# Latent attention: the gate projection as 128-feature tiles between the heads

## The diff under test

`mla_gate` is cut. Its first tile of 128 features (`mla_gate0`) runs between `mla_cq` and `q_up`, in bank 3, with the latent transposes around it. The other seven (`mla_gate1`) run in the heads of pairs 0 to 6, in bank 7: each head has two pieces of six products, one after the query transposes and one after the key transposes. The silu of the seven is made of a tanh on ScalarE and two operations on GpSimd. Query transposes, key transposes and values now share bank 6, so that the values wait until ScalarE has brought out the next keys. The loops over pairs are unrolled. The latents' own squares, roundings and transposes run in a shorter stretch, between `mla_cq` and `q_up`. The normed input is kept at another place, with no other effect.

```diff
-        Linear("mla_gate", w_in, 8, columns(672, 1696), False, H0, items("h_mla")),
+        Linear("mla_gate0", w_in, 8, columns(672, 800), False, H0, items("h_mla"), by_tile=True),
         Linear("q_up", ...),
         Linear("kv_up", ...),
+        Linear("mla_gate1", w_in, 8, [(800, 896)], False, H0, items("h_mla"), by_tile=True),
...
-        linear("mla_gate", late={4: latents(0, 4), 6: latents(4, 5)})
-        pe.wait_ge(S("src_ready"), source(first_item["latent"] + 4))
+        linear("mla_cq", 0, second={4: latents(0, 2)})
+        mla_gate_tile(lin["mla_gate0"], 0, 3, 0, 5)
+        latents(2, 5)()
+        mla_gate_tile(lin["mla_gate0"], 0, 3, 5, KD)
         linear("q_up")
...
+        def mla_gate_tile(L, j, bank, a, b):
+            r = L.load0 + j
+            if a == 0:
+                pe.wait_ge(S("lo_ready"), r + 1)
+                if j:
+                    pe.wait_ge(S("mla_gate1_read"), j)
+            wh, wl = slab(w_hi[r % 2], L, KD, P), slab(w_lo[r % 2], L, KD, P)
+            for k in range(a, b):
+                mm = three(ps[bank][:, :], wh[:, k, :], wl[:, k, :], *L.acts[k], k == 0, k == KD - 1)
+            if b == KD:
+                mm.then_inc(S("ring_used"), 1)
...
         def mla_values(h, pair, first):
...
+            pe.wait_ge(S("kT_ok"), min(h + 3, HEADS))
...
-        def mla_pair(i, first=False, last=False):
...
+        def mla_step(h, s, i):
+            first, last = h == 0, h == HEADS - 1
+            mla_scores(h, s, first)
...
+            if not last:
+                mla_q(h + 1, 1 - s)
+            if i < PAIRS - 1:
+                mla_gate_tile(lin["mla_gate1"], i, 7, 4 * s, 4 * s + 2)
+            if not last:
+                mla_k(h + 1, 1 - s)
+            if i < PAIRS - 1:
+                mla_gate_tile(lin["mla_gate1"], i, 7, 4 * s + 2, 4 * s + 4)
             if not first:
-                mla_values(a - 1, i - 1, False)
...
+                mla_values(h - 1, (h - 1) // 2, h == 1)
+            mla_probs_T(h, first)
...
-        mla_pair(0, first=True)
-        with pe.Fori(1, PAIRS - 1) as i:
-            mla_pair(i)
-        mla_pair(PAIRS - 1, last=True)
+        for h in range(HEADS):
+            mla_step(h, h % 2, h // 2)
...
+        split_to(lin["q_up"].load0)
+        act.wait_ge(S("mla_cq_read"), 8)
+        latent_squares((0, 1))
+        latents(2, 4)
+        latent_squares((2, 3))
+        latents(4, 5)
+        split_to(lin["q_up"].load0 + 1)
+        act.wait_ge(S("mla_gate0_read"), 1)
+        act.activation(sgm[0][:, :], sgm[0][:, :], ACT.Silu).then_inc(S("sg_ready"), 1)
         act.wait_ge(S("lat_ok"), 1)
...
+        def mla_silu(j):
+            pool.wait_ge(S("mla_tanh"), j)
+            link(pool.tensor_scalar(tmp[1][:, :], tmp[1][:, :], 1.0, None, ALU.add))
+            pool.tensor_tensor(sgm[j % 2][:, :], tmp[1][:, :], sgm[j % 2][:, :], ALU.mult).then_inc(S("sg_ready"), 1)
```

More of the change, by code:

```diff
@@ L80, in __init__ @@
         self.n = len(groups)
-        self.lpg = (kt + 1) // 2
+        self.lpg = groups[0][1] // P if by_tile else (kt + 1) // 2
 class Chain:
@@ L183, in build @@
     pTh, pTl = put("pTh", [P, 2, T], 52, F32R), put("pTl", [P, 2, T], 56, F32R)
-    pe_out = [put("pe_out0", [P, KD, T], 0, of=base), put("pe_out1", [P, KD, T], 32)]
-    h0h, h0l = put("h0h", [P, KD, T], 44, F32R), put("h0l", [P, KD, T], 60, F32R)
+    pe_out = [put("pe_out0", [P, KD, T], 0, of=SG), put("pe_out1", [P, KD, T], 32)]
     pTh0, pTl0 = put("pTh0", [P, 2, T], 36, F32R), put("pTl0", [P, 2, T], 40, F32R)
@@ L195, in build @@
     prT = put("prT", [P, TRI], 5)
-    lat_sq = put("lat_sq", [P, MB, 672], 4)
+    lat_sq = put("lat_sq", [P, MB, 672], 56)
     sq_tok = put("sq_tok", [P, MB, 4 * QK], 4, of=SGM)
@@ L307, in build @@
     CQ = [(cqh[:, k, :], cql[:, k, :]) for k in range(5)]
-    H0 = [(h0h[:, k, :], h0l[:, k, :]) for k in range(KD)]
+    H0 = A0
     OM = [(o_m[:, k, 0:T], o_m[:, k, T:2 * T]) for k in range(KD)]
@@ L374, in build @@
                "gate1": ("g_read", 0), "g_v": ("g_read", 8), "g_u": ("g_read", 24), "g_g": ("g_read", 40)}
+    bank_free = {"mla_gate0": [("mla_cq_read", 4), ("src_ready", source(first_item["latent"] + 4))], "mla_gate1": [("mla_gate1_read", 7)] * 2}
     group_read = []
@@ L381, in build @@
             group_read.append((L.read, L.read0 + 4 * (g + 1)))
[L382 to L385, removed]
+            if L.by_tile:
+                for c in range(c0, c0 + w, P):
+                    loads.append((L, 0, L.kt, c, P))
+            else:
+                for k0 in range(0, L.kt, 2):
                     loads.append((L, k0, min(2, L.kt - k0), c0, w))
         n_groups += L.n
+        if L.name in bank_free:
+            group_read[L.group0:] = bank_free[L.name]
+            n_groups = len(group_read)
     LOOPED = ("g_g",)
@@ L394, in lat_bank @@
     def lat_bank(k):
-        return 4 * (lin["q_up"].group0 % 2) + k % 4
+        return (1, 2, 4, 5, 6)[k]
     def end_load(name):
@@ L522, in group @@
                         pe.wait_ge(S("x_new"), 4 + n + 1)
+                    if L.name == "q_up" and g == k == 0 and n == 3:
+                        pe.wait_ge(S("mla_gate0_read"), 1)
                     mm = products(k, n)
@@ L597, in _ @@
         pe.wait_ge(S("ones_ok"), 2)
-        linear("mla_cq", 0)
         def latents(first, last):
             def do():
-                G = lin["q_up"].group0
-                pe.wait_ge(S(group_read[G - 2][0]), group_read[G - 2][1])
+                pe.wait_ge(S("mla_cq_read"), 8 if first else 4)
                 for k in range(first, last):
-                    if k == 4:
-                        pe.wait_ge(S("src_ready"), source(first_item["latent"]))
                     for m in range(MB):
@@ L612, in latents, with to_T @@
             return do
-        linear("mla_gate", late={4: latents(0, 4), 6: latents(4, 5)})
-        pe.wait_ge(S("src_ready"), source(first_item["latent"] + 4))
+        def mla_gate_tile(L, j, bank, a, b):
[13 more added lines that the diff above has]
+        mla_gate_tile(lin["mla_gate0"], 0, 3, 5, KD)
         linear("q_up")
-        def to_T(s, ring, sem, bank=7):
+        def to_T(s, ring, sem, bank=6):
             for m in range(MB):
@@ L627, in mla_q @@
             pe.wait_ge(S("kT_ok"), h)
+            if h > 2:
+                pe.wait_ge(S("o_read"), h - 2)
             to_T(s, q_ring, "qT_done")
@@ L667, in mla_values @@
             t.then_inc(S("o_done"), 1)
-        def mla_pair(i, first=False, last=False):
-            a, b = 2 * i, 2 * i + 1
-            mla_scores(a, 0, first)
+        def mla_step(h, s, i):
+            first, last = h == 0, h == HEADS - 1
+            mla_scores(h, s, first)
             if first:
                 pe.wait_ge(S(group_read[G + 3][0]), group_read[G + 3][1])
-            mla_q(b, 1)
-            if not first:
-                mla_values(a - 1, i - 1, False)
[L677 to L685, removed]
+            if not last:
[6 more added lines that the diff above has]
+                mla_gate_tile(lin["mla_gate1"], i, 7, 4 * s + 2, 4 * s + 4)
+            if not first:
+                mla_values(h - 1, (h - 1) // 2, h == 1)
+            mla_probs_T(h, first)
         G = lin["kv_up"].group0
@@ L1152, in sin_cos, with latents, latent_squares @@
             act.activation(cos_t[:, :, :], turns, ACT.Sin).then_inc(S("sin_ok"), 1)
[L1154 to L1158, removed]
+        def latents(a, b):
+            for s in items("latent", a, b):
+                hi(s)
+        linear("mla_cq", extra=[nothing] * 3 + [the_masks, sin_cos, nothing, lambda: latents(0, 2)], near=True)
+        def latent_squares(rows):
+            for m in rows:
                 for (a, b), to in (((0, Q_LORA), lat_ss[:, m:m + 1]), ((Q_LORA, Q_LORA + KV_LORA), lat_ss[:, MB + m:MB + m + 1]),
@@ L1201, in _, with head_T @@
         linear("q_up", q_read)
-        def head_T(h, s, sem, to, g, ok, bank=7):
+        def head_T(h, s, sem, to, g, ok, bank=6):
             act.wait_ge(S(sem), h + 1)
@@ L1237, in o_hi, with mla_tanh, mla_pair @@
             act.activation(chunk(buf, pair), t[:, :], ACT.Copy).then_inc(S("act_hi"), 1)
-        def mla_pair(i, first=False, last=False):
+        def mla_tanh(j):
+            act.wait_ge(S("mla_gate1_read"), j)
+            act.wait_ge(S("sg_ready"), j)
+            act.activation(tmp[1][:, :], sgm[j % 2][:, :], ACT.Tanh).then_inc(S("mla_tanh"), 1)
+        def mla_pair(i):
             a, b = 2 * i, 2 * i + 1
+            first, last = i == 0, i == PAIRS - 1
             probs(a, 0, first, lambda: head_T(b, 1, "qT_done", qT, "q", "qT_ok"))
             head_T(b, 1, "kT_done", kT, "k", "kT_ok")
+            if not last:
+                split_to(lin["mla_gate1"].load0 + i + 1)
             if not first:
+                mla_tanh(i)
                 act.wait_ge(S("o_done"), a)
-            kv = kv_tok[:, i:i + 1, :, :] if isinstance(i, int) else kv_tok[:, bass.ds(i, 1), :, :]
```

(60 more changed lines are left out.)

## What the kernel has to compute

```python
def mla_layer(x, ...):
    h = rmsnorm(x, ln_g)
    proj = h @ w_in                      # 1024 -> 384 + 256 + 32 + 1024
    c_q, c_kv, k_rope, gate = jnp.split(proj, [384, 640, 672], axis=-1)
    q = (rmsnorm(c_q, q_norm_g) @ w_q_up).reshape(B, S, 16, 96)
    kv = (rmsnorm(c_kv, kv_norm_g) @ w_kv_up).reshape(B, S, 16, 128)
    ...                                  # head norms, rope on 32 of 96 features
    o = causal_softmax_attention(q, k, v)
    o = o.reshape(B, S, 1024) * jax.nn.silu(gate)
    return x + o @ w_out
```

## Where the time went without the edit

| what | value |
|---|---|
| time before, median of 3 | 1353.39 us (1350.48 to 1353.78) |
| the profiled execution's own time | 1351.43 us |
| its span in the trace | 1349.6 us |
| TensorE (PE) busy | 1317.7 us, 98% |
| VectorE (DVE) busy | 751.0 us, 56% |
| ScalarE (ACT) busy | 622.7 us, 46% |
| GpSimd (POOL) busy | 282.0 us, 21% |
| granted TensorE clock, share of full | 0.9 or more in all 40 slices |
| in 200 to 220 us, inside the heads: PE, DVE, ACT busy | 19.77, 17.10, 13.79 of 20 us |
| in 100 to 120 us, inside `mla_gate` and after: PE, DVE, ACT busy | 19.98, 9.21, 9.92 of 20 us |

### One profiled run, no edit

How to read it: one execution, slowest core, us unless ns; L and a number is a source line. 1 busy time by engine, 2 the same in 40 slices (tenths; PEclk the granted TensorE clock), 3 DMA queues, 4 the chain that set the end, 5 groups by cost and what they waited for, 6 DMA issues and landing times. The chain is left out here.

```text
span 1349.6 us, 18281 instructions
## 1 busy us (share of the span) xinstructions
PE 1317.7 (98%) x6494; PEld 1095.5 (81%) x6494; DVE 751.0 (56%) x1236; ACT 622.7 (46%) x1108; POOL 282.0 (21%) x343
## 2 busy tenths in 40 slices
PE   7999999999999999999999999999999999999997
PEld 6989777788888888888888878888888888878876
DVE  5445688833753235798444643336467237578734
ACT  5336866622532234898244423424334224346534
POOL 2101844100000006674000000000000000677510
PEclk9999999999999999999999999999999999999999
DMA  5423200022222232001222323331333322311111
GB/s 189 115 67 106 70 1 0 1 94 94 94 94 94 94 98 88 18 0 32 103 101 93 95 78 98 105 94 51 95 108 103 110 94 63 110 43 37 35 60 63
DMA packets 63515, 104.05 MB, mean 77 GB/s; under 512 B 3428, under 2 KB 21080, under 8 KB 63320
## 3 DMA queue, kind: packets, MB, share of 16 engines
q1 hardware_dynamic: 62384, 99.44, 23.2%
q0 software_dynamic: 944, 3.65, 0.9%
q10 hardware_dynamic: 120, 0.05, 0.0%
HBM read 101.03 MB, written 2.10 MB: 76 GB/s over the span
## 5 line engine op out<-in xcount | busy, mean ns | idle before, releaser
L1531 DVE TENSOR_TENSOR w_lo<-stage,w_hi 128x1024 fp32r<-128x1024 f32 (+4 forms) x188 | 223.7, 1190 | 450.7 <-ACT w_hi L1016 450.7
L1016 ACT ACTIVATE w_hi<-stage 128x1024 fp32r<-128x1024 f32 (+4 forms) x188 | 191.8, 1020 | 475.4 <-PE ps L469 475.0
L467 PE MATMUL ps<-a0h,w_hi 128*128 128x512 f32 x448 | 177.4, 396 | 3.0 <-DVE q_lo L2061 3.0
L468 PE MATMUL ps<-a0l,w_hi 128*128 128x512 f32 x448 | 174.8, 390 | 0.0
L469 PE MATMUL ps<-a0h,w_lo 128*128 128x512 f32 x448 | 174.8, 390 | 0.0
L2133 POOL TENSOR_TENSOR small<-small 128x16 f32<-128x16 f32 (+2 forms) x15 | 33.4, 2224 | 504.2 <-DVE small L1609 360.0
L467 PEld LDWEIGHTS ps<-a0h,w_hi 128*128 128x128 f32 x448 | 84.4, 188 | 22.1 <-issue 4.7
L467 PE MATMUL ps<-w_hi,a0h 128*128 128x512 f32 x256 | 101.2, 395 | 0.0
L467 PE MATMUL ps<-a1h,w_hi 128*128 128x512 f32 x256 | 99.9, 390 | 0.3 <-DVE w_lo L1531 0.3
L469 PE MATMUL ps<-w_hi,a0l 128*128 128x512 f32 x256 | 99.7, 389 | 0.0
L468 PE MATMUL ps<-w_lo,a0h 128*128 128x512 f32 x256 | 99.6, 389 | 0.0
(11 more groups left out here) (313 smaller groups left out, 2980.4 us busy)
## 6 DMA issues: line engine op xcount, KB each, us to landing
stage<-in_a_w_in SPq DMA_DIRECT2D x48, 512.0 KB, 3.7
stage<-in_ple_w_gate SPq DMA_DIRECT2D x16, 512.0 KB, 3.3
stage<-in_w_kv_shared SPq DMA_DIRECT2D x16, 512.0 KB, 3.5
stage<-in_sb_w_in SPq DMA_DIRECT2D x16, 512.0 KB, 3.5
stage<-in_a_w_out SPq DMA_DIRECT2D x16, 512.0 KB, 3.3
stage<-in_b_w_in SPq DMA_DIRECT2D x16, 512.0 KB, 3.9
stage<-in_mla_w_in SPq DMA_DIRECT2D x8, 512.0 KB, 3.7
stage<-in_mla_w_out SPq DMA_DIRECT2D x8, 512.0 KB, 3.3
```

Of the source, the lines that this page charges most:

```text
L467: pe.matmul(bank, wh, mh, start=start, stop=False)
L468: pe.matmul(bank, wh, ml, start=False, stop=False)
L1016: act.activation(slab(w_hi[r % 2], L, nk, w), slab(stage[r % 4], L, nk, w), ACT.Copy).then_inc(S("hi_ready"), 1)
L1531: dve.tensor_tensor(slab(w_lo[r % 2], L, nk, w), slab(stage[r % 4], L, nk, w), slab(w_hi[r % 2], L, nk, w), ALU.subtract)\
```

## Forecast, written ahead of the run

TensorE was taken to bound the kernel, starting a full-width product every 0.222 us. Terms: -6 (head pauses) + 5 (gate heads) + 3 (head 14) + 2 (before query up-projection) = +4 us, so 1357.5 us, between 1350.5 and 1364 us.

## On the chip

New time over old: 1.0053, so slower.

| kernel | median, us | range | ratio to before, 95% interval |
|---|---|---|---|
| before | 1352.11 (6 runs) | 1350.48 to 1353.78 | |
| changed | 1359.12 (6 runs) | 1357.72 to 1359.91 | 1.0053 [1.0042, 1.0064] |

The change makes the kernel slower by 0.53%, 7 us. The profiled execution of it took 1359.91 us with a span of 1358.1 us, 8.5 us over the span before.

The account below looks back on a forecast made before the run.

Parts of the forecast that it names:

- the 2 us ahead of the query up-projection: Before the query up-projection: latents' squares, roundings and root line up on ScalarE and VectorE with little product work; 2 us of waiting.
- No product is removed, so only pauses count: Whole kernel: the change only moves seven gate tiles, so it can win only the heads' present pauses and loses what it adds.
- Pauses won back, 6 us: Heads: present TensorE pauses can be won, about 2.3 us in head 0, about 3 us over six turns; with head 1 some 6 us.
- The loop's turns: Turns of the loop over heads: each costs TensorE some 0.45 us around a 0.23 us pause; six turns about 3 us.
- the prediction's two terms, 5 us lost and 3 us won: Heads: 5 us lost before key transposes in some 13 heads, against about 3 us to be won at six loop turns.
- About 0.4 us lost before the keys in each gate head: Between query and key transposes: a 1.33 us gate piece does not cover the query eviction; about 0.4 us per head, 5 us.
- The step that the second gate piece about covers the key eviction: After the key transposes in gate heads: the key eviction ends 3.93 us after query transposes start, so values should not wait.
- Head 14 loses 3 us: Head 14, without gate piece: keys wait for queries, values for keys; 3.9 us where 0.9 us of work lies, 3 us lost.
- The other side: Rival: ScalarE evicts queries early enough, latents hide behind the first tile, only head 14 loses; about 1350 us, no separate chance given.

## Review

### Why the prediction was right, and where its terms were off

The measured outcome is 7 us slower (1359.12 against 1352.11 us, ratio 1.0053 [1.0042, 1.0064]). The main cause is head 14, the first head without a gate piece: it takes 12.71 us where it took 6.76 us, 5.95 of the 8.35 us by which the heads of the profiled execution grew beyond the moved work. With the old order of values and keys put back in that head alone, it took 6.70 us, and the kernel 1355.32 us, ratio 1.0022 [1.0012, 1.0032]. A gate head is one with two pieces of six gate products, each about 1.46 us long; heads 0 to 13 are such, 14 and 15 are not. The prediction said slower, 1357.5 us with a range of 1350.5 to 1364 us, and time and direction held. That the time came within 1.6 us is in part luck: head 14 and head 1 cost more than forecast, and the 2 us ahead of the query up-projection did not come.

**No product is removed, so only pauses count.** Right: both kernels have 6494 matmuls. That the moved tiles cost their own time and no more was nearly right. The starts of full-width products lie 0.2275 us apart and not 0.222 us; the lower figure divides 20 us by 90 products, two of which only reach into the window. Six of them are then 1.37 us, and behind transposes a piece took 1.46 us from its first product to the next work.

**Pauses won back, 6 us (2.3 us in head 0, 3 us in the loop's turns, the rest in head 1).** Head 0 gave 2.08 us. Head 1 gave nothing and lost 1.09 us: the key transposes wait 1.66 us there for the queries, since VectorE, which makes the low part of a gate weight slab first (1.66 us), brings the row maxima late, and ScalarE stands idle for 2.09 us before its exponentials. The loop's turns gave what was forecast. At a turn it was 1.53 to 1.58 us from the first transpose of the probabilities to the next score; now it is 1.09 us in every head but 14. With the shorter way from scores to query transposes that is 3.2 us over heads 2 to 13. These heads still lost 3.40 us net, where the prediction's two terms, 5 us lost and 3 us won, made 2.

**About 0.4 us lost before the keys in each gate head, as the queries are brought out late.** The size was near: beyond the 1.46 us that a gate piece takes, TensorE stood 0.36 us in every other head, and 0.48 us and in two cases 0.76 us in those between, 5.6 us over heads 2 to 13; by the trace's own count it is 6.8 us in 14 waits, those of heads 1 and 14 among them. The mechanism was too narrow. When ScalarE brought the queries out one exponential earlier, the keys no longer waited in heads 2 to 13, but in seven of the gate heads the trace shows the values waiting for the keys, and the heads stayed at 9.83 and 9.98 us (from 9.87 and 10.00 us). The step that the second gate piece about covers the key eviction, so that the values should not wait, held only while the first wait delayed everything; what bounds a gate head then is VectorE's row maxima and behind them four exponentials and two evictions in a row on ScalarE, ahead of values that write the bank the keys leave. The Trainium skill, "PSUM — Partial Sum Buffer", section "PSUM bank collisions raise a hardware error", asks for semaphores by bank and quadrant, not by address; no run here drops that wait within one bank, but it is why values and keys in one bank must be ordered at all.

**Head 14 loses 3 us, because its keys wait for the queries and its values for the keys.** This is the mis-sized term: it measured 5.95 us. The waits were sized right (from query transposes to values it was 263.05 - 259.11 = 3.94 us, 0.9 us of it work, forecast 3.9 us). Missed was what follows: during the second wait the granted clock fell to 0.50, half of full, and the eight values products took 4.40 us where they take 2.15, the probability transposes 1.80 us for 1.09. With twelve products whose result nobody reads put into the waits, head 14 held the full clock and took 9.86 us, 2.85 us less with 2.7 us more of work. That shows the clock term by itself in the trace; the whole kernel took 1358.28 us, ratio 1.0046 [1.0029, 1.0063], too near to 1359.12 us to show it.

**Waiting of 2 us ahead of the query up-projection.** It did not come there. The first product of `q_up` starts at 66.93 us; with the 38.22 us of moved work that is 105.15 us, where it was 106.43 us. Of this gain 0.8 us is there at 31 us already, before the first transpose of a latent. A pause of that kind came inside `q_up`: from one product at 73.03 us to the next at 74.19 us, of which some 1.0 us is idle. It lies behind a root on GpSimd (70.57 us, 1.65 us long) that ScalarE waits for before it splits the next weight slab. The stage from the first product of `q_up` to the first score grew by 0.86 us, and up to the first score the kernel gained 0.42 us.

The sum by places, in the profiled executions (the forecast 5 us spread over 13 heads, the 6 us as the prediction divides them):

| place | forecast, us | measured, us |
|---|---|---|
| up to the first score | +2 | -0.42 |
| head 0 | -2.3 | -2.08 |
| head 1 | -0.3 | +1.09 |
| heads 2 to 13 | +1.6 | +3.40 |
| head 14 | +3 | +5.95 |
| behind the heads | 0 | +0.6 |
| sum | +4 | +8.5 |

By the medians it is 7 us. The clock behind head 14's waits is 2.96 us of the 8.5.

**The other side** that the prediction named, gate heads without a loss and about 1350 us, did not come: an earlier eviction of the queries alone left the kernel at 1357.84 us, ratio 1.0042 [1.0028, 1.0056], and with head 14 mended as well it was 1354.18 us, ratio 1.0015 [1.0006, 1.0025].

What stays open: the kernel with the old order in head 14 and the changed one are 3.8 us apart by the medians, where the traces of the heads show 5.9 us. One execution of each kernel has its heads on record. The mean granted clock of the changed kernel's six lay between 0.993 and 0.996, that of the four with the twelve products more between 0.994 and 0.998, so not every execution loses the same stretch to the clock, and how often head 14 does is not known.

### What to carry to other kernels

When filler work is spread over the steps of a loop, look at the steps that get none: there the new order of waits stands bare, and a pause on TensorE costs twice, once as a wait and once more in the matmuls behind it if the granted clock falls. Keep the old order in those steps, which gained 3.8 us by the medians here. Products without use in their place kept the clock up, but gained 0.8 us by the medians, no more than the spread.

Before moving one operation earlier on a helper engine, add up all that the engine must do until the last thing that TensorE waits for, and see what the engine itself waits for at the start; if that sum is the limit, the wait only moves. And work taken out from between two transposes must be replaced by as much work, not by less: 2.16 us of values covered an eviction that 1.46 us of gate products did not.

### What the runs showed of the hardware

In the changed kernel's profiled execution the granted clock fell to 0.50 in the second of two pauses of TensorE, 1.58 and 1.12 us by the trace with 0.64 us of transposes between them, and it was back at 1.00 for the stretch from 269.25 us. A single pause of 1.66 us in head 1 of the changed kernel, with gate products before and behind it, left the values at their usual 2.15 us. With the queries brought out early the two pauses of head 14 were 0.93 and 1.77 us by the trace, and the clock was 0.57 over the 3.9 us after it:

```profile
255.30:261.80 6.50, 3.81 (x22) 2.53 (x21) 5.07 (x18) 4.50 (x12) 0.00 (x0) 1.00 0.00 1
261.80:265.70 3.90, 3.90 (x8) 2.21 (x9) 0.00 (x0) 0.27 (x1) 2.75 (x2) 0.57 0.02 4
265.70:266.80 1.10, 1.10 (x13) 1.10 (x12) 0.69 (x1) 0.63 (x1) 0.00 (x0) 1.00 0.00 0
```

The busy row of PE counts these slow matmuls as full work (97%); only the distance between starts and the clock row show the loss.

The clock also goes with the spread between executions of one kernel. Of the 20 executions of the kernel before that ran beside the experiments, the seven with a mean granted clock of 0.994 took 1353.33 to 1353.92 us, and the other 13, at 0.996 to 0.998, took 1350.35 to 1352.22 us.
